# A two-layer hybrid mixer and MoE block on one core: shorter context columns, states and convolutions ahead of the second attention, expert loads and other work issued in another order

## Chip, core and metric

The kernel runs on one core of a Trainium2 chip, in one launch. The metric is device time in microseconds: the median of three runs is 1903.09 us (1900.08 to 1904.02). All tensors are float32.

## What is computed

Two layers work on 256 latent tokens (`x`) and 256 context tokens (`ctx`) of width 1024, 512 rows in four blocks of 128 (blocks 0 and 1 are latent, 2 and 3 context). Cut to what matters here:

```
for i in range(2):
    mod  = silu(c) @ w_ada[i] + b_ada[i];  modc = silu(c_ctx) @ w_ada[i] + b_ada[i]
    hx, hc = rms_norm(x)*(1+mod[1])+mod[0],  rms_norm(xc)*(1+modc[1])+modc[0]
    q, k, v, z, xbc, dt, hy = split(h @ w_in[i])          # for both streams
    att  = sliding-window attention of x on x and ctx (8 heads), ctx on ctx
    ssd  = scan in both directions; the context's last state starts the latent scan
    hyena = short convolution, then two long convolutions (as DFT matmuls) with gates
    x  = x  + mod[2]  * (merge(att, ssd, hyena) @ w_out[i])
    xc = xc + modc[2] * (the same for ctx)                 # only in layer 0
    layer 0: dense SwiGLU of both streams;  layer 1: top-2 of 8 experts, x only
return x
```

In the last layer the context gives keys, values and the scan's states, but no output of its own: its q, its z (the gate of the scan's output) and its C (by which the scan's output is read) are not used.

## The kernel before, in words

Each engine has its own program, written out by hand: TensorE (PE) from line 524, SyncE (SP, all DMA issues), GpSimd (POOL, the rsqrt of norms), ScalarE (ACT) and VectorE (DVE). They meet at counted semaphores. PE results go to two rings of three PSUM banks: `V`, emptied by DVE, and `S`, emptied by ACT. A ring is used strictly in order, so PE's `open()` waits until the bank's result of three openings ago has been taken; `drained()` waits for all. What an engine does next is what stands next in its program.

Order of the work: `start_modulation` (L607: modulation tiles 0 to 3 and the long-convolution filter), `first_projections` of layer 0 (L667; from the hyena products on, PE alternates `hy_product`, `ssd_scores`, `ada_products`, `ssd_outputs`, `ssd_grams`), `attention(0)` (L802), `output(0)`, the dense FFN (`ffn_jobs`, L1140), then `second_projections` (L722), `attention(1)`, `output(1)` (L958), `route` (L988), and the eight experts (`expert_job`, L1026).

- **Attention** goes by units, a unit being one head of one block (32 in layer 0, 16 in layer 1), in a software pipeline: in iteration `i` PE makes the scores of unit `i` (L821), transposes the probabilities of `i-1` (L831) and multiplies by V for `i-2` (L844); DVE masks and takes the maximum (L2087), ACT does the exponential. Into the iterations are sown, by tables: the short convolutions of hyena (DVE, L2166 to L2169, channel `i` in iteration `i`), their transposes (L917), the long convolutions (`HY_FWD` L931, `HY_SPEC`, `HY_INV` L942), and in layer 1 the scan (`scan(i)`): in iterations 0 to 3 a weighing (DVE `weigh`), a matmul (`states`, L874), a copy (`take_states`, L1880), then `carry_states`; later `ssd_scores`, `ssd_grams`, `ssd_outputs`.
- `y_told_at` says at the end of which iteration DVE tells that a block of the merged output is complete (L2120); PE then transposes it (`turn_y`, L626), ACT and DVE copy the halves (`take_y`, L2134), and the product with `w_out` follows: in layer 0 in quarters inside the attention (`X_TURNS`, `X_QUARTERS`), in layer 1 behind it.
- **SSD of layer 0**: DVE runs, for block `b`: `turn_keys`, `ssd_mix`, `ssd_decays` of `b+1` (takes the bank of `ssd_scores`), a modulation sum, `ssd_sums`. ACT copies the hyena product `ch`, a modulation tile, then takes the exponentials of the decays of block `ch`.
- **Route**: logits of both blocks (one bank), the top two on DVE, then the weights of both choices (with an exponential on ACT), positions and counts, then the gather matrix of expert 0; meanwhile PE transposes the normed rows back (L994).
- **Experts**: each expert has six chunks (five of 512 columns, one of 256) of gate, up and down weights; a full chunk is 6.29 MB (1024 x 512 x 4 B, three times), an expert 34.6 MB, all eight 276.8 MB. Three slots hold a chunk each: chunk `s` is in slot `s % 3`. SP loads a slot's upper rows when PE has used those of three chunks ago (`upper_used`), its lower rows when that chunk's products are done (`gu_full`), its down rows after `down_used`. Expert 0 and the even ones run with 96 rows a chunk, the odd ones with 64. Behind the last `w_out` tile SP waits until it is used (`sp.wait_ge(*tile_done[own[-1][0]])`, L1341), and then loads the router and the chunks in order. Slot 2 lies over `HT`, in which the normed rows for the router stood.

Of the kernel before, what the change touches and what calls it, by code (L numbers as in the profile page):

```python
# [11 lines left out]
P = 128  # L12
# [30 lines left out]
MSLOTS = 3  # L43
MSLOT = 12288
# [97 lines left out]
def hybrid_block(nc, A, out):  # L142
    with ExitStack() as ctx:
# [26 lines left out]
        ht = HT.rearrange("p (k t) -> p k t", k=KD)  # L170
        gates = [GATE[:, :].rearrange("p (g s d) -> p g s d", g=2, s=2),
# [338 lines left out]
        X_TURNS = {19: 0, 20: 1}  # L510
        X_QUARTERS = {21: (0, 0), 23: (0, 1), 24: (1, 0), 26: (1, 1), 27: (0, 2), 29: (0, 3), 30: (1, 2), 32: (1, 3)}
        assert all(i > y_told_at(0, b) - 1 for i, b in X_TURNS.items())
# [3 lines left out]
        SCAN_STATES, SCAN_SEG, SCAN_GRAM, SCAN_OUT, SCAN_NORM = [0, 1, 2, 3], [4, 6], [5, 7], [6, 8], 9  # L516
# [9 lines left out]
        def _(pe):  # L526
# [49 lines left out]
            def ada_products(layer, t):  # L576
# [8 lines left out]
                home = 0 if t in FIRST_TILES else 2 if t in LATE_TILES else 4  # L585
# [17 lines left out]
            def start_modulation():  # L603

                filter_stage(0, 0)
                ada_products(0, 0)
                ada_products(0, 1)  # L607
                ada_sums()
                filter_stage(0, 1)
                ada_products(0, 2)  # L610
                ada_sums()
                filter_stage(0, 2)
                ada_products(0, 3)
                ada_sums()
                ada_sums()
# [13 lines left out]
            def xbc_products(layer):  # L629
# [41 lines left out]
            def first_projections(layer=0):  # L671
# [32 lines left out]
                ssd_scores(layer, 2)  # L704
# [21 lines left out]
            def second_projections():  # L726
# [29 lines left out]
                for ch in range(3, 6):  # L756
                    hy_product(1, w, ch)
                tile_ends(S)

            def scan(i):  # L760

                if i in SCAN_STATES:
                    states(1, i)
# [26 lines left out]
            def x_rows_out(i):  # L790

                if i in X_TURNS:
# [1903 lines left out]
```

## Time and profile before

| | |
|---|---|
| Median of three runs | 1903.09 us |
| The profiled execution, its own time | 1905.59 us |
| Its span, first to last instruction | 1903.8 us |
| Mean granted TensorE clock | 0.958 |
| Busy: PE / DVE / ACT / POOL | 1791.8 / 551.0 / 257.3 / 32.9 us |
| HBM read | 434.92 MB |

The profiled execution stands 2.5 us above the median, and 1.8 us of its time lie outside the span. A clock of 1.00 is 2.4 GHz, 0.50 is 1.2 GHz. A timeline row gives start, duration, engine, line, operation, out<-in, shapes, how many instructions were merged, and in brackets the idle time before it and what ended it.

### The profile page before, as it was taken

To read this page: it belongs to the slowest core of one execution; us is meant where nothing else is said; L and a number is where in the kernel's file an instruction comes from. 1 tells how busy PE (TensorE), PEld (TensorE's weight loads), DVE (VectorE), ACT (ScalarE), POOL (GpSimd) and SP (SyncE) were. 2 spreads that over 40 slices of the span, in tenths; PEclk is the share of its full clock that TensorE was granted. 3 is DMA by queue.
4 is the path that set the end of the run, shared out by engine and by line. 5 is a ranking of instruction groups with operands and counts; after the bars stand their busy time and mean duration, and the time that the engine had idled before them with its cause. 6 is when DMAs were issued, how large, how long until landed. Compare 5 with 4: busy or idle time off the path is not lost.

```text
span 1903.8 us, 21751 instructions
## 1 busy us (share of the span) xinstructions
PE 1791.8 (94%) x9206; PEld 998.0 (52%) x9206; DVE 551.0 (29%) x1367; ACT 257.3 (14%) x592; POOL 32.9 (2%) x44
## 2 busy tenths in 40 slices
PE   5999799788999999999999978999999989998997
PEld 2454454564777777777656555444434333443442
DVE  2206566553332244210223862222010110101012
ACT  1221133222000000000022321101101000110010
POOL 0001000000000000000010000000000000000000
PEclk7999889899999999999999788899999989999999
DMA  9221242133755578553302013999999999999997
GB/s 335 106 77 62 104 177 88 45 105 117 236 200 198 166 263 298 202 177 100 122 34 78 1 43 126 394 388 394 390 393 388 387 394 390 393 386 393 387 394 262
DMA packets 227089, 437.46 MB, mean 230 GB/s; under 512 B 9640, under 2 KB 79656, under 8 KB 226856
## 3 DMA queue, kind: packets, MB, share of 16 engines
q1 hardware_dynamic: 226984, 435.99, 63.3%
q8 instruction: 75, 1.23, 0.3%
q14 instruction: 30, 0.25, 0.0%
HBM read 434.92 MB, written 1.05 MB: 229 GB/s over the span
## 4 chain that ended last, share of the span: by engine, by line
PE 73%; SPq 16%; DVE 5%; DMA 3%; issue 2%; ACT 1%; POOL 0%; POOLq 0%; DVEq 0%; ACTq 0%
PE bank L1147 16%; SPq L1362 13%; PE bank L546 12%; PE bank L1160 8%; PE bank L1035 7%; PE bank L1091 4%; PE bank L1042 3%; PE bank L643 3%; SPq L1372 3%; DMA mem<-in_moe_w_down 2%; PE bank L821 2%; PE bank L1098 2%; PE bank L661 2%; PE bank L844 1%; PE bank L582 1%
## 5 line engine op out<-in xcount | busy, mean ns | idle before, releaser
L1035 PE MATMUL bank<-mem,X 128*64 128x512 f32 (+1 forms) x1536 | 318.9, 562 | 0.7 <-ACT X L1452 0.7
L1147 PE MATMUL bank<-mem 128*128 128x256 f32 x1408 | 313.2, 381 | 1.5 <-ACT mem L1452 1.5
L1147 PEld LDWEIGHTS bank<-mem 128*128 128x128 f32 x1408 | 267.6, 191 | 50.8 <-issue 14.4
L546 PE MATMUL bank<-mem 128*128 128x512 f32 (+1 forms) x608 | 225.1, 528 | 3.1 <-ACT mem L1452 2.9
L1452 ACT ACTIVATE mem<-bank 128x512 f32<-128x512 f32 (+3 forms) x208 | 97.1, 481 | 750.8 <-PE bank L1147 446.6
L1035 PEld LDWEIGHTS bank<-mem,X 128*64 128x64 f32 x1536 | 104.5, 137 | 178.8 <-issue 170.4
L546 PEld LDWEIGHTS bank<-mem 128*128 128x128 f32 x608 | 116.5, 195 | 102.8 <-issue 94.3
L1757 DVE TENSOR_TENSOR GATE<-GATE,bank 128x256 f32<-128x256 f32 (+1 forms) x72 | 23.9, 359 | 483.0 <-ACT GATE L1452 483.0
L1160 PE MATMUL bank<-mem 128*128 128x512 f32 x352 | 158.1, 592 | 0.0
L1091 PE MATMUL bank<-mem,GATE 128*64 128x512 f32 x640 | 144.6, 594 | 1.0 <-DMA mem<-in_moe_w_down 1.0
L1452 ACT ACTIVATE GATE<-bank 128x256 f32<-128x256 f32 (+2 forms) x120 | 41.3, 372 | 534.4 <-PE bank L1035 372.7
L1160 PEld LDWEIGHTS bank<-mem 128*128 128x128 f32 x352 | 66.9, 190 | 65.8 <-issue 63.6
L1091 PEld LDWEIGHTS bank<-mem,GATE 128*64 128x64 f32 x640 | 45.2, 137 | 89.0 <-issue 86.7
L1042 PE MATMUL bank<-mem,X 128*32 128x256 f32 x1408 | 87.8, 380 | 0.0
L2470 DVE SCALAR_TENSOR_TENSOR Y<-mem,small,Y 128x512 f32<-128x512 f32 x112 | 84.1, 751 | 3.5
L1757 DVE TENSOR_TENSOR mem<-mem,bank 128x256 f32<-128x256 f32 (+1 forms) x64 | 27.5, 437 | 169.1 <-ACT mem L1452 160.8
L643 PE MATMUL bank<-mem 128*128 128x512 f32 x128 | 70.7, 645 | 1.9 <-ACT mem L1452 1.9
L1042 PEld LDWEIGHTS bank<-mem,X 128*32 128x32 f32 x1408 | 46.7, 110 | 47.4 <-issue 17.8
L1757 DVE TENSOR_TENSOR small<-bank,mem 128x8 f32<-128x8 f32 (+1 forms) x24 | 4.0, 166 | 187.3 <-PE bank L644 77.6
L821 PE MATMUL bank<-mem 64*128 64x512 f32 (+1 forms) x96 | 51.6, 622 | 1.7 <-DVE small L2087 0.6
L1415 POOL TENSOR_TENSOR small<-small 128x1 f32<-128x1 f32 (+4 forms) x30 | 31.9, 1065 | 1142.2 <-DVE small L1754 1142.1
L1757 DVE TENSOR_TENSOR mem<-mem 128x512 f32<-128x512 f32 (+3 forms) x88 | 46.9, 548 | 1.5
(231 smaller groups left out, 1404.6 us busy)
## 6 DMA issues: line engine op xcount, KB each, us to landing
mem<-in_moe_w_gate SPq DMA_DIRECT2D x80, 1024.0 KB, 15.1
mem<-in_moe_w_up SPq DMA_DIRECT2D x80, 1024.0 KB, 14.8
mem<-in_moe_w_down SPq DMA_DIRECT2D x40, 2048.0 KB, 16.6
mem<-in_w_ada SPq DMA_DIRECT2D x24, 1024.0 KB, 5.9
mem<-in_w_ada SPq DMA_DIRECT2D x10, 2048.0 KB, 8.1
mem<-in_ffn_w_gate SPq DMA_DIRECT2D x20, 1024.0 KB, 5.5
mem<-in_ffn_w_up SPq DMA_DIRECT2D x20, 1024.0 KB, 8.1
mem<-in_ffn_w_down SPq DMA_DIRECT2D x20, 1024.0 KB, 10.0
```

Of the source, the lines that this page charges most:

```text
L546: last = mm(o, lhsT(k), rhs(k), start=(k == 0), stop=(k == KD - 1))
L643: last = mm(o[:, :], ht[:, k, b * P:b * P + P], w[:, k, :], start=k == 0, stop=k == KD - 1)
L821: V.close(mm(o[:, 0:hi - lo], qt[64 * g:64 * g + 64, j, b * P:b * P + P], kt[64 * g:64 * g + 64, lo:hi]))
L1035: last = mm(o[64 * h:64 * h + 64, 0:n], xe[:, k, 0:64], gu[:, k, :, n // 2 * h:n // 2 * h + n // 2], start=k == 0, stop=k == KD - 1)
L1042: last = mm(bank[3][32 * q:32 * q + 32, 0:2 * P], xe[:, k, 64:ROWS], gu[:, k, :, P * q:P * q + P], start=k == 0, stop=k == KD - 1)
L1091: last = mm(bank[half][64 * half:64 * half + 64, :], mat[s][:, at64:at64 + 64], w, **ends(f))
L1147: last = mm(TILE_BANKS[n % 3][:, 256 * w:256 * w + 256], gu[:, k, w, f * P:f * P + P], ht[:, k, 256 * J:256 * J + 256], k == 0, k == KD - 1)
L1160: last = mm(bank[2 * b + half][:, :], at[n % 2][:, b * P:b * P + P], dn[:, f, half * 512:half * 512 + 512], s == 0 and f == 0, s == STEPS - 1)
L1362: sp.dma_start(mgu[i][:, k0:k0 + 4, x, 0:n], w[k0 * P:(k0 + 4) * P, lo:lo + n].rearrange("(k p) f -> p k f", p=P)).then_inc((upper_in, low ...
L1452: return nc.scalar.activation(o, i, func, **kw)
L1757: return v.tensor_tensor(o, a, b, op)
L2470: ins = v.scalar_tensor_tensor(out=a, in0=w, scalar=scale, in1=a, op0=ALU.mult, op1=ALU.add)
```

## The change

In layer 1 (the second) the context's z columns and its C channel are not computed; the states and four short convolutions go ahead of the attention, the long convolutions come four units (the second one three) sooner, and the scan's other steps too; output block 0 is turned inside the attention; the last product has block 0's transposes inside it, logits go block by block, the normed rows for the router stand in `GATE` (`hx`) and no longer in `HT`; expert weights load from the moment both output blocks are told, with chunk 0 in slot 1 and chunk 1 in slot 0. In layer 0 the first transposes are done in halves around modulation tile 3, two hyena products stand ahead of the scan's scores, and the turns of blocks 0 and 1 are one and two iterations later. ACT follows the new order in its own program. Core of the diff:

```diff
+SLOT_OF = [1, 0, 2]
...
-        HY_FWD = [[(7, 8), (12, 13)], [(7, 8), (12, 13)]]
-        HY_SPEC = [[(8, 9), (13, 14)], [(8, 9), (13, 14)]]
-        HY_INV = [[(10, 11), (15, 16)], [(10, 11), (15, 16)]]
-        HY_NORM = [[17, 18], [16, 17]]
+        HY_CONV = [{i: [i] for i in range(6)}, {0: [4], 1: [5]}]
+        HY_TURN = [{i + 1: [i] for i in range(6)}, {0: [0, 1], 1: [2, 3], 2: [4, 5]}]
+        HY_FWD = [[(7, 8), (12, 13)], [(3, 4), (9, 10)]]
+        HY_SPEC = [[(8, 9), (13, 14)], [(4, 5), (10, 11)]]
+        HY_INV = [[(10, 11), (15, 16)], [(7, 8), (12, 13)]]
+        HY_NORM = [[17, 19], [13, 14]]
...
-        X_TURNS = {19: 0, 20: 1}
+        Y_TURNS = [{20: 0, 22: 1}, {15: 0}]
-        SCAN_STATES, SCAN_SEG, SCAN_GRAM, SCAN_OUT, SCAN_NORM = [0, 1, 2, 3], [4, 6], [5, 7], [6, 8], 9
+        SCAN_SEG, SCAN_GRAM, SCAN_OUT, SCAN_NORM = [0, 3], [1, 5], [2, 6], 7
...
@@ PE, start_modulation (layer 0)
                 ada_sums()
                 filter_stage(0, 1)
+                ada_sums()
                 ada_products(0, 2)
                 ada_sums()
+                for b in range(2):
+                    c.hear(xn_ready)
+                    turn_half(b, 0, S)
+                ada_products(0, 3)
+                for b in range(2, NB):
+                    c.hear(xn_ready)
+                    turn_half(b, 0, S)
+                ada_sums()
+                for b in range(NB):
+                    turn_half(b, 1, V)
                 filter_stage(0, 2)
-                ada_products(0, 3)
-                ada_sums()
-                ada_sums()
...
@@ PE, xbc_products and kvz_block
-                    S.close(over_k(o[:, :], lambda k: w[:, k, ch * P:ch * P + P], lambda k: ht[:, k, :]))
+                    n = NTOK if layer == 0 or ch < 3 else SEQ
+                    S.close(over_k(o[:, 0:n], lambda k: w[:, k, ch * P:ch * P + P], lambda k: ht[:, k, 0:n]))
...
+                n = 512 if b in blocks_out(layer) else 256
                 for k in range(KD):
-                    last = mm(o[:, :], ht[:, k, b * P:b * P + P], w[:, k, :], start=k == 0, stop=k == KD - 1)
+                    last = mm(o[:, 0:n], ht[:, k, b * P:b * P + P], w[:, k, 0:n], start=k == 0, stop=k == KD - 1)
...
@@ PE, first_projections (layer 0)
                 ssd_outputs(layer, 0)
                 ssd_grams(layer, 1)
-                ssd_scores(layer, 2)
                 w = tile(384)
                 hy_product(layer, w, 3)
+                ssd_scores(layer, 2)
                 ada_products(0, LATE_TILES[1])
                 ada_sums()
                 ssd_outputs(layer, 1)
                 ssd_grams(layer, 2)
+                hy_product(layer, w, 4)
                 ssd_scores(layer, 3)
-                hy_product(layer, w, 4)
...
@@ PE, second_projections
                 turn_qk(1)
                 w = tile(384)
-                for ch in range(3, 6):
-                    hy_product(1, w, ch)
+                states(1, 0)
+                hy_product(1, w, 3)
+                states(1, 1)
+                hy_product(1, w, 4)
+                states(1, 2)
+                hy_product(1, w, 5)
+                states(1, 3)
...
@@ PE, output(1)
-                turn_y(0)
-                turn_y(1)
                 w0 = tile(512)
                 product(w0, 0)
+                turn_y(1)
                 product(w0, 1)
                 w1 = tile(512)
                 product(w1, 0)
-                product(w1, 1)
-                to_features(xn, [0, 1], xn_ready)
+                last_product(w1)
+                logits(0)
+                to_features(xn, [1], xn_ready)
+                logits(1)
...
@@ SP, layer 1, behind the last w_out tile and c.hear(y_ready, 2)
-                sp.wait_ge(*tile_done[own[-1][0]])
...
+                        if e == 0:
+                            rows_loads(0, 0, 0, wg, wu)
+                            rows_loads(0, 0, 1, wg, wu)
+                            down_loads(0, 0, wd)
+                            sp.wait_ge(*tile_done[own[-2][0]])
+                            rows_loads(0, 1, 0, wg, wu)
+                            down_loads(0, 1, wd)
+                            rows_loads(0, 2, 0, wg, wu)
+                            sp.wait_ge(*tile_done[own[-1][0]])
+                            rows_loads(0, 1, 1, wg, wu)
+                            rows_loads(0, 2, 1, wg, wu)
+                            sp.wait_ge(x_ready, NB + 2)
+                            down_loads(0, 2, wd)
+                        for s in range(MSLOTS if e == 0 else 0, MSTEPS):
...
@@ DVE, second_projections, behind decay_sums(1)
+                take_keys()
+                dve.wait_ge(a_free, marks["xsb", 1])
+                for b in range(NB):
+                    weigh(1, b)
+                    convolve_hy(1, b)
+                    take_states(1, b)
+                carry_states(1)
...
@@ DVE, attention: the telling of y stands ahead of the attention's norm
+                    for b in blocks_out(layer):
+                        if i == y_told_at(layer, b):
+                            dve.sem_inc(y_ready, 1)
                     for b in blocks_out(layer):
                         if i == att_norm_at(layer, b):
...
-                    if layer == 0 and i in X_TURNS:
-                        take_y(X_TURNS[i])
+                    if i in Y_TURNS[layer]:
+                        take_y(Y_TURNS[layer][i])
...
@@ DVE, expert 0: positions and gather first, then counts and the weights of the two choices
                     route()
                     build_gather(0, 0, 0.0)
+                    sizes_and_weights()
```

## Rows read from the trace of the kernel before

**Rows 1.** Windows: stretch, us, PE, PEld, DVE, ACT, POOL, clock, DMA, GB/s.
```profile
185.00:251.40 66.40, 51.22 (x266) 29.47 (x265) 35.71 (x113) 9.53 (x16) 1.01 (x1) 0.87 0.41 145
1046.90:1144.00 97.10, 82.28 (x396) 57.27 (x397) 71.75 (x212) 30.74 (x71) 4.48 (x5) 0.83 0.06 22
1144.00:1171.90 27.90, 27.90 (x66) 12.35 (x65) 5.75 (x9) 1.15 (x3) 0.55 (x1) 0.98 0.00 0
1171.90:1201.40 29.50, 21.76 (x107) 20.81 (x105) 15.71 (x67) 7.84 (x17) 0.55 (x1) 0.60 0.99 356
1201.40:1885.30 683.90, 664.33 (x4738) 268.94 (x4738) 83.72 (x240) 59.71 (x158) 0.00 (x0) 0.99 1.04 390
```

**Rows 2.** PE in order of time, expert stage: starts of experts 0, 1, 2, a wait.
```profile
1201.41 3.65 PE L1035 MATMUL bank<-mem,X 128*64 128x512 f32 x16 [0.69 <-ACT X L1452]
...
1300.10 7.09 PE L1035 MATMUL bank<-mem,X 128*64 128x512 f32 x32
...
1367.46 3.60 PE L1035 MATMUL bank<-mem,X 128*64 128x512 f32 x16
...
1543.41 3.68 PE L1091 MATMUL bank<-mem 128*64 128x512 f32 x8 [9.11 <-DMA mem<-in_moe_w_down]
```

**Rows 3.** SP in order of time: DMA issues of expert weights.
```profile
1172.64 0.58 SPq L1362 DMA_DIRECT2D mem<-in_moe_w_gate  x1
...
1303.93 0.37 SPq L1362 DMA_DIRECT2D mem<-in_moe_w_gate  x1
```

**Rows 4.** PE in order of time, first products of layer 0.
```profile
54.15 8.42 PE L546 MATMUL bank<-mem 128*128 128x512 f32 x19 [2.86 <-ACT mem L1452]
```

**Rows 5.** PE in order of time, scan of layer 0.
```profile
178.07 7.03 PE L546 MATMUL bank<-mem 128*128 128x512 f32 x16
...
190.02 1.16 PE L880 MATMUL bank<-const_b,small 128*128 128x128 f32 x8 [0.89 <-DVE Y L1757]
197.94 2.07 PE L880 MATMUL bank<-mem,small 128*128 128x128 f32 x8 [6.76 <-DVE mem L1757]
199.80 8.59 PE L546 MATMUL bank<-mem 128*128 128x512 f32 x16
...
219.41 2.07 PE L880 MATMUL bank<-mem,small 128*128 128x128 f32 x8 [3.97 <-DVE mem L1757]
221.28 8.09 PE L546 MATMUL bank<-mem 128*128 128x512 f32 x16
```

**Rows 6.** DVE in order of time, the same stretch.
```profile
211.27 0.17 DVE L1757 TENSOR_TENSOR small<-bank,mem 128x8 f32<-128x8 f32 x1 [10.09 <-PE bank L596]
```

**Rows 7.** PE in order of time, attention of layer 0: turn of block 0.
```profile
356.35 1.97 PE L626 MATMUL bank<-const_b,Y 128*128 128x128 f32 x8 [7.85 <-DVEq L2120]
...
362.55 3.72 PE L546 MATMUL bank<-mem 128*128 128x256 f32 x16
```

**Rows 8.** PE in order of time, projections of layer 1.
```profile
989.06 1.10 PE L643 MATMUL bank<-mem 128*128 128x512 f32 x2
...
1030.90 3.72 PE L546 MATMUL bank<-mem 128*128 128x256 f32 x16
```

**Rows 9.** DVE by line, attention of layer 1: busy us, mean ns; idle.
```profile
L2087 DVE CUSTOM_DVE_ANT_0 mem<-bank,mem 128x512 f32<-128x512 f32 x16 | 11.0, 689 | 18.6 <-PE bank L821 18.3
...
L1757 DVE TENSOR_TENSOR Y<-mem,small 128x256 f32<-128x256 f32 x8 | 3.0, 418 | 0.0
...
L2167 DVE SCALAR_TENSOR_TENSOR mem<-mem 128x256 f32<-128x256 f32 x6 | 2.9, 485 | 0.2
...
L1880 DVE COPY X<-bank 128x256 f32<-128x256 f32 x6 | 2.4, 422 | 3.2 <-PE bank L874 3.2
```

**Rows 10.** PE in order of time, end of layer 1's attention to the logits.
```profile
1140.05 1.97 PE L626 MATMUL bank<-const_b,Y 128*128 128x128 f32 x8 [7.64 <-DVEq L2120]
...
1176.54 1.97 PE L626 MATMUL bank<-const_b,Y 128*128 128x128 f32 x8 [3.52 <-DVE Y L1821]
1180.01 6.97 PE L546 MATMUL bank<-small,mem 128*128 128x8 f32 x32 [1.51 <-ACT mem L1452]
```

More of the change, by code:

```diff
@@ L923, in hyena @@
                             continue
-                        if m == 0 and order == 0:
+                        if m == 0:
                             pe.wait_ge(a_free, marks["hturned", layer, 5])
@@ L945, in hyena, with last_product @@
                         V.close(last)
+            def last_product(w):
+                pe.wait_ge(a_free, turned_y[1][0])
+                pe.wait_ge(v_free, turned_y[1][1])
+                lower, upper, o = S.open(), V.open(), V.open()
+                featured[0] = S.n, V.n - 1
+                for k in range(KD):
+                    if k == 6:
+                        c.hear(xn_ready)
+                        for r, turned_to, k0 in ((S, lower, 0), (V, upper, 4)):
+                            for q in range(4):
+                                lo = (k0 + q) * P
+                                last = nc.tensor.transpose(turned_to[:, q * P:q * P + P], xn[:, 0, lo:lo + P], ident)
+                            r.close(last)
+                    last = mm(o[:, :], ht[:, k, P:2 * P], w[:, k, :], start=k == 0, stop=k == KD - 1)
+                V.close(last)
+                tile_ends(V)
             def output(layer):
@@ L1467, in squares, with features @@
                     c.done()
-            def features(layer, blocks, wh):
+            def features(layer, blocks, wh, told=False):
                 coef = coefs[layer]
                 for b in blocks:
-                    if b == 0 or (layer == 1 and b == 2):
+                    if not told and (b == 0 or (layer == 1 and b == 2)):
                         c.hear(coef_ready)
@@ L1476, in features @@
                     for k in range(4):
-                        last = f(ht[:, k, b * P:b * P + P], o[:, k * P:k * P + P], ACT.Identity,
+                        last = f((hx if (layer, wh) == (1, 2) else ht)[:, k, b * P:b * P + P],
+                                 o[:, k * P:k * P + P], ACT.Identity,
                                  scale=coef[:, wh + 1, k, s:s + 1], bias=coef[:, wh, k, s:s + 1])
@@ L1502, in silu @@
                     c.hear(conv_ready)
-                    c.tell(f(xbcs[:, ch, :], conv[:, ch % 2, :], ACT.Silu), xbc_ready)
+                    n = NTOK if layer == 0 or ch < 3 else SEQ
+                    c.tell(f(xbcs[:, ch, 0:n], conv[:, ch % 2, 0:n], ACT.Silu), xbc_ready)
                 def kvz(b):
@@ L1628, in hyena @@
                 nb, n = 2 * ns, SEQ * ns
-                if 1 <= i <= 6:
-                    ch = i - 1
+                for ch in HY_TURN[layer].get(i, []):
                     take_copy(hyu[:, 0:nb, ch * P:ch * P + P],
@@ L1813, in scales, with half_scale @@
                 c.done()
+            def half_scale(half):
+                c.done()
+                x = coefs[0][:, 1, 4 * half:4 * half + 4, :]
+                link(v.tensor_scalar(x, x, 1.0, None, ALU.add))
+                ins = tt(x, x, bc(feat[:, F_N1 + 4 * half:F_N1 + 4 * half + 4], 2), ALU.mult)
+                if half == 0:
+                    c.tell(ins, coef_ready)
+                    c.done()
+                else:
+                    link(ins)
             def normalize(layer, blocks):
@@ L2076, in attention @@
                 c.done()
+            def attention(layer):
+                nb = len(blocks_out(layer))
+                if layer == 0:
+                    take_keys()
                 us = units(layer)
@@ L2117, in attention @@
                         scan(i)
-                    for b in blocks_out(layer):
-                        if i == y_told_at(layer, b):
-                            dve.sem_inc(y_ready, 1)
-                    if layer == 0 and i in X_TURNS:
-                        take_y(X_TURNS[i])
+                    if i in Y_TURNS[layer]:
+                        take_y(Y_TURNS[layer][i])
                     if layer == 0 and i in X_QUARTERS:
```

176 lines of the change are left out of this document (93 added, 83 removed).

## The prediction

> **What bounds the kernel now.** I read the windows by stage first, then each engine in order of time, and the waits last. The longest stage is the experts: there the DMA engines are busy without a pause (share 1.04, 390 GB/s) while PE is at work for 664 of 684 us [rows 1]. Which of the two bounds is told by their paces. PE needs 98.7 us for an expert with 96 rows and 67.4 us for one with 64, 166.1 us a pair [rows 2]; a pair's weights are 69.2 MB, 177 us at 390 GB/s. So PE gets ahead of the weights, and its first wait of size for a load, 9.11 us, comes at 1543, behind its second pair [rows 2]. From there the stream sets the end. All weights are 276.8 MB, 710 us; the stream starts at 1172.64 [rows 3], 28.8 us ahead of PE's first expert at 1201.41 [rows 2], which I call p.
>
> In the first expert it is the other way round: three slots hold 18.9 MB, 48 us of stream, and each refill waits until PE frees a slot. SP's issue at 1303.93, p + 102.5 [rows 3], is of that kind. So what the stream may have done by then is fixed by PE's own steps.
>
> Before p there are no loads to speak of in layer two (shares 0.06 and 0.00 [rows 1]); chains of PE, DVE and ACT set the time there. A wait of PE in layer one or two therefore counts in full, if nothing takes its place, and a shift of p is a shift of the end.
>
> **The change, part by part.** Gains are positive, in microseconds of the profiled execution.
>
> *Start of layer 0.* PE waits 2.86 for ACT's features before its first products [rows 4]. Half-wise transposes let the lower halves be finished earlier; DVE's upper halves still come last. Gain at most the wait, loss at most an added pair of bank hand-overs: -1 to 2.9; I take 0.9, a third, as one of two engines is relieved.
>
> *Scan of layer 0.* PE has two holes, 6.76 and 3.97, both for DVE's decays, and 0.89 ahead of the scores each time [rows 5]. With the hyena product of 7.03 ahead of the scores, the product fills the hole. Behind it the clock falls: the same product takes 8.59 and 8.09 right after the holes, 2.62 more than two of 7.03, and the second half of the scores 2.07 where the first takes 1.16, twice 0.91 [rows 5]. Sum 10.7 + 1.8 + 2.6 + 1.8 = 16.9; less 1.0, my estimate for the gram's bank, which `hy_product` now takes sooner from the ring. 16.0. DVE is not what then bounds: it waits 10.09 for PE in the same stretch, for a modulation sum queued on PE behind the product [rows 6], and is busy only 35.7 of 66.4 [rows 1]. ACT's copy of the product stands behind the decays of the next block in its order, and is wanted only three openings later. Low end 5, if only the small hole and what follows it go; high end 17.
>
> *Attention of layer 0.* PE stands 7.85 at the turn of block 0, until DVE tells it; the product follows at 362.55 [rows 7]. One iteration later the wait is filled by scores and transposes, but DVE's list up to there is the same and one maximum longer, so the product comes when it came. Then the other block's turn stands ahead of it. I take -0.6; bounds -2 and 3 (at most 7.85).
>
> *Left-out columns.* A chain of 16 instructions takes 7.03 at 512 columns [rows 5] and 3.72 at 256 [rows 8]: 3.3 less. The C channel is one such chain, the two context blocks of kvz two: 9.9. There the step is 1.10 with an 8-column product in between [rows 8], so I bound it by 5 and 10.3. By the Trainium skill, "TensorE: Matmul & The Clock Gate", LDWEIGHTS (loading the stationary operand), a load takes its columns over 1.2 in nanoseconds, 107 for 128, however few columns move: were the four loads of a step bare, it would be 0.47 + 0.43 against 1.10, the gain of kvz 3.2 and not 6.6, and the sum 3.4 smaller. In 3.72 for 16 the trace shows no bare load.
>
> *Attention and output of layer two.* In this attention DVE is busy 71.75 of 97.1, and PE 82.3 at a clock of 0.83 [rows 1]; DVE waits 18.6 for scores [rows 9], PE 7.64 for DVE at its end [rows 10]: they wait for each other, iteration by iteration. Moved ahead are four convolutions of three passes of up to 485 ns (5.5), the weighing (3.0), the states' copies (2.4) [rows 9], and the carry, eight passes of 422 ns by the copies' price (3.4): 14.3 of DVE. With them go 3.2 of waits for the states [rows 9]. Both blocks are now told some 95 after the attention's start (the turn stands 93 behind it [rows 1, 10] and block 1 follows by 2); then 95 - 14.3 - 3.2 = 78. What they cost in front: four rounds of weighing 0.76, convolution 1.4, copy 0.6 and matmul with hand-over 0.9, 14.6, and 1.4 for the keys' copies; so attention starts 16 behind the last turn of q and k, and not 10.9 (three hyena products [rows 8] stand there now and then lie beside it). PE is done with the units 3.5 before block 1 is told; block 0 is turned by then, its product fills that gap. Four products are 27.9 [rows 1], turn and copies 1.7, block 0's transposes inside the last one 1.0. From the turn of q and k the products end at 16 + 74.5 + 30.6 = 121, today at 10.9 + 125 = 136 [rows 1]: 14.8 gained. Bounds 0 (all of it paid back in front) and 20 (the front hidden beside the hyena products).
>
> *Tail to the first expert.* 29.5 at a clock of 0.60 [rows 1]. Block 0's transposes leave it (1.0), half of the logits' 6.97 [rows 10] lie beside block 1's norm (3.5), and the weights of the two choices stand behind the gather (0.85, five small DVE operations of some 0.17 [rows 6]); less 0.4 for a second bank. 4.7. PE's waits here, 3.52 and 1.51 [rows 10], stay. Bounds 1 and 8. POOL's rsqrts stay in their order and are single (0.55 busy [rows 1]).
>
> *Expert loads.* SP has the router and chunks queued behind `y_ready` and three waits on tiles and x; the two w_out tiles are issued ahead, so nothing else stands behind these waits. The stream can start some 51 before p; 48 us later the slots are full, and it stands until PE's first use of an upper half, 5 behind p. By p + 102.5 the old stream had moved 29.5 x 356 + 102.5 x 390 = 50.5 MB [rows 1], 8.0 chunks; the new one, held by PE, 8.2. So the early start gives about 1, no more. Bounds 2 and, if loads for slots in another order make PE wait in expert 0, -8.
>
> Sum: 0.9 + 16.0 - 0.6 + 9.9 + 14.8 + 4.7 + 1.0 = 46.7. The profiled execution, 1905.59 with 1.8 outside its span of 1903.8, stands 2.5 above the median; it would come to 1858.9, the median to 1903.09 - 46.7 = 1856.4. All low ends together give 0, all high ends 63, 1840.
>
> **The rivals.**
>
> A: the scan of layer 0 keeps its hole. If DVE's or ACT's decays come as much later as the product lies ahead, some 12 of 16 are lost: 1868. For it: the wait's releaser is DVE [rows 5], and DVE's 35.7 is the sum of a chain in turns with ACT. Against: DVE stands 10.09 for PE [rows 6].
>
> B: the attention of layer two is no shorter overall. The front-loaded block is serial, DVE to PE to DVE with nothing else ready, and the attention keeps its pace of ACT's exponentials and PE. Then 14.8 is lost: 1871. Against: DVE's 71.75 is the longest after PE at its reduced clock [rows 1]. A and B together: 1883.
>
> D: the earlier stream counts in full: PE of the first expert does not gate it, and the lead of 28.8 grows to 48: 19 more, 1837. Against: [rows 3].
>
> C, the other sign: PE's clock stays at its lower level, 1.2 GHz, from the attention of layer two to the first expert. PE's work there at the upper level is 82.28 x 0.83 + 27.9 x 0.98 + 21.76 x 0.60 = 109 [rows 1]; my forecast gives the stretch 130 from the attention's first score. At the lower level throughout PE alone needs 218: 88 more, 1944. It decides, against my other gains, where the stretch passes 177, that is below a mean clock of 0.61 (today's mean by busy time is 0.82). For it: the clock is 0.60 in the tail [rows 1], and a hole of 6.76 took it down in the scan: 8.59 for 7.03 [rows 5]; the new front part is a series of short matmuls with holes between. Against: 0.83 and 0.98 in the stages before [rows 1], where the holes are as many and the hyena products now lie among them. The Trainium skill, "TensorE: Matmul & The Clock Gate", Part 1, has it that the slow state is the default and activity releases it; by that rule the front part would start slow, and the trace's slow product after the hole agrees. It is the same case.
>
> No part shows at all, because each is hidden by a later wait: 1903. Only the stream could hide them, and it starts with y, so it moves with them.
>
> **How the numbers follow.** Forecast 0.62 (some 1848 to 1864), A 0.12, B 0.11, A and B 0.04, D 0.05, C 0.04, none 0.02. 1856.4 is the likeliest case. The range, 1845 to 1877, takes in the forecast, A and B, and leaves out about 0.15 to 0.2 with the ends of the forecast's own bounds. A measurement of this kernel can tell 0.2%, 3.8 us, from no change: faster 0.94, same 0.02, slower 0.04.
>
> **What the changed profile would show.** Scan: the product of channel 3 directly behind the grams, scores of block 2 behind it without a hole of 6.76, product times near 7.03, and the end of the stage some 16 sooner. Projections of layer two: a 256-column step near 0.7. Front: four rounds of weighing, convolution and copy ahead of the first score, which is some 16 behind the turn of q and k; DVE's busy time in the attention near 57; both blocks told some 78 after its start. SP: first expert load some 50 ahead of PE's first expert, which stands near 1155 in the span; a pause of the DMA around it; 390 GB/s after it; the last loads near 1838. I am wrong if the first expert comes sooner and the end does not follow, if the end moves by more than the first expert, if a wait of over 5 for DVE stays in the scan, or if the four rounds take over 25.

## The result and the profile after

The changed kernel takes 1885.09 us in the median (1883.93 to 1889.5), against 1903.55 before in the same comparison: ratio 0.9908, 95% interval 0.9894 to 0.9923. It is faster by 18 us, where 46.7 were forecast and 1877 was the slow end of the range. The profiled execution has a span of 1882.1, 21.7 below that of before; the parts below are taken from these two. That is 3.2 more than the medians differ by: the profiled execution before stands above its median, the one after below.

First the windows of the changed kernel: the context's two kvz blocks, the xbc products up to the sums behind them, the new front part (from the last turn of q and k to the first score), the attention's units, the w_out products, the tail, and the first expert in two halves (columns as in [rows 1]).

```profile
955.70:974.90 19.20, 19.16 (x64) 16.57 (x65) 3.54 (x7) 0.38 (x1) 4.39 (x2) 0.54 0.00 1
974.90:1000.40 25.50, 25.50 (x67) 12.82 (x67) 18.00 (x43) 9.21 (x13) 1.90 (x2) 0.95 0.19 63
1016.50:1032.80 16.30, 14.08 (x58) 10.62 (x57) 10.75 (x30) 2.68 (x5) 0.00 (x0) 1.00 0.34 129
1032.80:1123.60 90.80, 82.71 (x381) 59.59 (x382) 58.97 (x181) 28.52 (x69) 3.38 (x4) 0.79 0.07 24
1123.40:1154.50 31.10, 29.69 (x83) 13.81 (x82) 9.42 (x18) 3.25 (x7) 1.10 (x2) 1.00 0.88 321
1154.50:1180.50 26.00, 19.52 (x99) 18.76 (x99) 13.06 (x57) 6.33 (x13) 0.54 (x1) 0.61 0.92 345
1180.50:1231.50 51.00, 49.69 (x439) 19.79 (x443) 5.37 (x26) 4.41 (x10) 0.00 (x0) 1.00 0.79 278
1231.50:1283.00 51.50, 51.50 (x442) 22.98 (x436) 14.84 (x77) 5.54 (x15) 0.00 (x0) 1.00 0.96 353
```

The same two stretches before, context blocks and units:

```profile
973.30:992.30 19.00, 18.97 (x64) 10.52 (x65) 3.54 (x7) 0.38 (x1) 4.39 (x2) 0.91 0.00 0
1046.90:1132.40 85.50, 78.55 (x380) 53.96 (x380) 63.95 (x193) 29.55 (x69) 1.36 (x2) 0.86 0.00 1
```

The clock column is the news. It is 0.54 in the context blocks, where the profile has PE busy without a pause, and was 0.91; it is 0.79 in the attention's units and was 0.86. In the units PE is busy 82.7 of 90.8 us: at 0.79 that is, as an estimate, 65 us of work at 2.4 GHz. DVE is down to 59.0, near the 57 forecast, and PE's waits in the units come to 4.6 us for DVE and 3.4 for ACT.

PE in order of time in the changed kernel: scan and first score of layer one; the first, third and last step of the context blocks; the front; units of the attention.

```profile
189.03 7.13 PE L556 MATMUL bank<-mem 128*128 128x512 f32 x16
196.00 1.05 PE L910 MATMUL bank<-const_b,small 128*128 128x128 f32 x8
197.90 1.16 PE L910 MATMUL bank<-mem,small 128*128 128x128 f32 x8 [0.85 <-DVE mem L1820]
...
234.88 1.95 PE L852 MATMUL bank<-mem 64*128 64x512 f32 x4 [0.43 <-DVE mem L2150]
...
955.74 0.67 PE L671 MATMUL bank<-mem 128*128 128x256 f32 x2 [1.91 <-ACT mem L1511]
...
957.04 1.19 PE L671 MATMUL bank<-mem 128*128 128x256 f32 x2
...
973.67 1.20 PE L671 MATMUL bank<-mem 128*128 128x256 f32 x2
...
1017.84 1.10 PE L904 MATMUL bank<-Y,mem 128*128 128x512 f32 x2 [1.33 <-DVE Y L1820]
...
1032.77 1.09 PE L852 MATMUL bank<-mem 64*128 64x512 f32 x2 [0.90 <-issue]
...
1037.01 1.12 PE L852 MATMUL bank<-mem 64*128 64x512 f32 x2 [0.77 <-DVE small L2167]
...
1039.65 0.48 PE L918 MATMUL bank<-mem 64*128 64x128 f32 x2 [0.46 <-DVE GATE L1991]
1040.69 0.48 PE L918 MATMUL bank<-mem 64*128 64x128 f32 x2 [0.55 <-DVE GATE L1991]
...
1049.49 2.07 PE L852 MATMUL bank<-mem 64*128 64x512 f32 x2
...
1070.14 1.55 PE L929 MATMUL bank<-X,mem 64*128 64x128 f32 x8 [1.94 <-DVE mem L1820]
...
1073.52 2.07 PE L852 MATMUL bank<-mem 64*128 64x512 f32 x2
...
1085.12 1.12 PE L852 MATMUL bank<-mem 64*128 64x512 f32 x2
...
1099.26 0.66 PE L861 MATMUL bank<-const_b,mem 128*128 128x128 f32 x4 [2.03 <-ACT mem L1511]
```

Three things are to be seen. In the scan the hole of 6.76 [rows 5] is 0.85 and the product takes 7.13. In the context blocks the same pair of products takes 0.67 in the first two steps and then 1.2, to the last step. In the attention the scores take 1.12 or 2.07, the same instructions at either level of the clock; the slow stretches stand behind a row of waits of 0.5 to 0.8 near 1037 to 1041, behind one of 1.94 for DVE at 1070, and behind one of 2.03 for ACT at 1099.

The balance against before, stage by stage, from first instructions of the stages on PE (positive is gained):

| Stage | Forecast | Measured |
|---|---|---|
| Start of layer one's projections (54.15 to 52.38) | 0.9 | 1.8 |
| Scan, to the first score (197.2 to 182.5 long) | 16.0 | 14.7 |
| Attention of layer one and its output, to the FFN (214.6 to 213.3) | -0.6 | 1.4 |
| FFN and first projections of layer two | 0 | -0.3 |
| Context's kvz and xbc (19.0 + 27.6 to 19.2 + 25.4) | 9.9 | 1.9 |
| Last turn of q and k to the last w_out product (136.1 to 138.0) | 14.8 | -1.9 |
| Tail to the first expert (29.3 to 26.0) | 4.7 | 3.3 |
| First expert to the end (702.4 to 701.6) | 1.0 | 0.8 |
| Sum | 46.7 | 21.7 |

All but two lines agree within 2 us. The two that don't, the columns and the attention of layer two, hold 24.7 of the missing 25.0. Two of the agreements say little. The 1.8 of the first line is gone 7 us later: PE's first products run at a clock of 0.76, where it was 1.00, and from 59.80 (59.83 before) on both kernels are level. Counted from there, the start gave nothing and the scan 16.5. And layer one's attention took 7.7 us longer in another execution of the same kernel, as the repeat below shows, so that its 1.4 is no test of the forecast.

### The profile page after: what moved, and what is told of

Same layout as the page of the kernel before. It is cut to its first block, busy times and chain, and to the rows that moved or that the text cites. A ratio compares the mean times of both kernels' runs of the same rounds, so it can differ in the third digit from the quotient of the medians.

```text
span 1882.1 us, 21753 instructions
## 1 busy us (share of the span) xinstructions
PE 1792.3 (95%) x9206; PEld 1009.5 (54%) x9206; DVE 550.2 (29%) x1370; ACT 255.7 (14%) x592; POOL 32.2 (2%) x44
## 4 chain that ended last, share of the span: by engine, by line
PE 76%; SPq 14%; DVE 5%; DMA 3%; issue 2%; ACT 1%; POOL 0%; POOLq 0%; DVEq 0%; ACTq 0%
PE bank L1197 16%; PE bank L556 11%; SPq L1410 11%; PE bank L1085 9%; PE bank L1210 8%; PE bank L1141 5%; PE bank L1092 3%; PE bank L671 3%; SPq L1418 2%; PE bank L852 2%; PE bank L1148 2%; PE bank L689 2%; DMA mem<-in_moe_w_down 1%; DVE mem L1820 1%; PE bank L874 1%
## 5 line engine op out<-in xcount | busy, mean ns | idle before, releaser
L1197 PEld LDWEIGHTS bank<-mem 128*128 128x128 f32 x1408 | 267.9, 191 | 50.9 <-issue 14.3
L556 PE MATMUL bank<-mem 128*128 128x512 f32 (+1 forms) x592 | 214.4, 519 | 6.9 <-DVE mem L2214 4.2
L1210 PE MATMUL bank<-mem 128*128 128x512 f32 x352 | 158.1, 592 | 0.0
L2567 DVE SCALAR_TENSOR_TENSOR Y<-mem,small,Y 128x512 f32<-128x512 f32 x112 | 84.1, 751 | 3.5
L1092 PEld LDWEIGHTS bank<-mem,X 128*32 128x32 f32 x1408 | 46.7, 110 | 47.4 <-issue 17.8
L671 PE MATMUL bank<-mem 128*128 128x512 f32 (+1 forms) x128 | 70.0, 641 | 1.9 <-ACT mem L1511 1.9
L1820 DVE TENSOR_TENSOR small<-bank,mem 128x8 f32<-128x8 f32 (+1 forms) x24 | 4.0, 165 | 174.5 <-PE bank L672 77.9
L1511 ACT ACTIVATE mem<-mem,small 128x512 f32<-128x512 f32 (+1 forms) x48 | 31.2, 650 | 124.5 <-DVE small L2171 124.5
## 6 DMA issues: line engine op xcount, KB each, us to landing
mem<-in_moe_w_up SPq DMA_DIRECT2D x80, 1024.0 KB, 14.7
```

Source lines behind the costliest of these rows:

```text
L556: last = mm(o, lhsT(k), rhs(k), start=(k == 0), stop=(k == KD - 1))
L671: last = mm(o[:, 0:n], ht[:, k, b * P:b * P + P], w[:, k, 0:n], start=k == 0, stop=k == KD - 1)
L1092: last = mm(bank[3][32 * q:32 * q + 32, 0:2 * P], xe[:, k, 64:ROWS], gu[:, k, :, P * q:P * q + P], start=k == 0, stop=k == KD - 1)
L1197: last = mm(TILE_BANKS[n % 3][:, 256 * w:256 * w + 256], gu[:, k, w, f * P:f * P + P], ht[:, k, 256 * J:256 * J + 256], k == 0, k == KD - 1)
L1210: last = mm(bank[2 * b + half][:, :], at[n % 2][:, b * P:b * P + P], dn[:, f, half * 512:half * 512 + 512], s == 0 and f == 0, s == STEPS - 1)
L1511: return nc.scalar.activation(o, i, func, **kw)
```

## The experiments

Theory: both missing terms were eaten by PE's clock, which stood at 1.2 GHz over stretches where the forecast had it at 2.4. Rival: the terms were wrong for another reason (loads, order, waits), and the clock is a sign of it. "Changed kernel" in the expectations is the one after the change. Ratios are to the kernel before.

**The columns.** The context's chains at full width again:

```diff
-                n = 512 if b in blocks_out(layer) else 256
+                n = 512
```

> Edit: in layer two the context's kvz chains run over all 512 columns again (the z columns are computed and not used); all else as in the changed kernel. Theory (clock): the halved chains ran at 1.2 GHz and the full ones will be back at 2.4 GHz after some steps, so two blocks take 19.0 us as in the kernel before against 19.2, the xbc products behind them 24 us against 25.4: time within 2 us of the changed kernel. Rival (the halved columns saved their 6.6 us and it was lost elsewhere): 5 to 7 us slower.

And the 8-column products out of the step:

```diff
                 for k in range(KD):
                     last = mm(o[:, 0:n], ...)
+                for k in range(KD):
                     dt_last = mm(d[:, 0:8], ...)
```

> Edit: in each kvz block of both layers the eight 8-column products stand behind the eight wide steps, not one behind each. Theory (clock): the stretch of narrow products between 256-column ones is what keeps the clock at its lower level in layer two's context blocks; apart, the 256-column chain runs at 2.4 GHz after a start and the two blocks take 12 to 15 us, not 19.2: 4 to 7 us faster. Rival (the clock stays low whatever the order, because of the wait of 1.91 us ahead): 18 to 20 us for the two blocks, no change within 2 us. For the blocks that were at 2.4 GHz before, no change within 1 us.

At full width the two blocks took 18.98 us and the xbc products 24.1, 43.1 together against 44.6 halved. The blocks in this run:

```profile
965.80:984.80 19.00, 18.96 (x64) 10.51 (x65) 3.55 (x7) 0.38 (x1) 4.39 (x2) 0.91 0.00 1
```

The stretch behind, up to the first score, took 34.1 instead of 32.4, so that in sum twice the columns cost nothing. Half of the expectation missed all the same: the whole took 1893.47 (0.9938), 8 us above the changed kernel. In the profiled execution those 8 us lie ahead of the edit, in layer one's attention and output (221.0 against 213.3 in the changed kernel's profile); two of the six executions took 1885.9 and 1887.0. What that is shows in the repeat below.

With the products apart the blocks took 12.15 and xbc 24.1, the whole 1878.74 (0.9870, interval 0.9856 to 0.9885), all as expected. PE in order of time in that run:

```profile
958.24 5.38 PE L671 MATMUL bank<-mem 128*128 128x256 f32 x16 [1.91 <-ACT mem L1512]
963.45 1.85 PE L673 MATMUL bank<-mem 128*128 128x8 f32 x16
965.15 3.70 PE L671 MATMUL bank<-mem 128*128 128x256 f32 x16
968.69 1.85 PE L673 MATMUL bank<-mem 128*128 128x8 f32 x16
970.39 24.30 PE L556 MATMUL bank<-mem 128*128 128x512 f32 x64
```

The same wait of 1.91 stands ahead. The first chain of 256 columns still has a slow part (5.38), the second has none (3.70). So the clock falls behind this wait in either form; what differs is whether it comes back. That the wait is what lets it fall is not shown, as no run takes it away. Blocks and xbc are 10.2 us shorter here than before the change (36.3 for 46.5), where 9.9 were forecast: at the upper clock the size of the term was right. Of this, 1.7 goes again in the stretch behind, 34.1 as at full width.

A later run, meant for the expert loads, showed that this is not certain either. Its code is the changed kernel's up to those loads, and PE had, in order of time:

```profile
957.95 0.67 PE L671 MATMUL bank<-mem 128*128 128x256 f32 x2 [1.91 <-ACT mem L1512]
...
961.70 1.20 PE L671 MATMUL bank<-mem 128*128 128x256 f32 x2
...
962.89 0.68 PE L671 MATMUL bank<-mem 128*128 128x256 f32 x2
...
968.78 0.68 PE L671 MATMUL bank<-mem 128*128 128x256 f32 x2
```

Here the interleaved form fell and came back after three slow steps, 12.1 us in all. So I repeated the changed kernel:

> Edit: none, the changed kernel once more. In the run loads_late, whose code is the same up to the expert loads, the two context blocks took 12.1 us and not 19.2, so the low clock there is no certain thing. Theory (a state that each execution may or may not fall into): context blocks 12 or 19 us, nothing between; the whole 1877 to 1890 us. Rival (19.2 is what this code takes and loads_late an exception of its chip): 19 us again.

19.5 us, 1885.26 in the median. Over all profiled executions with the halved, interleaved form the blocks took 19.2, 19.2, 19.4, 19.2, 19.5 and once 12.1; with the products apart 12.2 in all four. One code, then, with two outcomes, of which the interleaved form mostly meets the longer. The repeat's profile also had the 221.0 of layer one, and its six times fall into two groups, 1884.4 to 1885.6 and 1890.9 to 1891.2. Layer one's attention and output, first in the changed kernel's profile, then in the repeat's:

```profile
235.00:448.10 213.10, 193.07 (x804) 114.11 (x805) 116.30 (x280) 63.84 (x154) 8.04 (x10) 0.93 0.25 85
235.50:456.50 221.00, 200.95 (x805) 117.43 (x805) 116.25 (x280) 63.95 (x154) 8.05 (x10) 0.89 0.24 82
```

The instructions and the busy time of DVE and ACT are the same; PE is busy longer, at a lower clock. So this stage has two lengths as well. Where a run's median stands some 7 us above what its stretch would give, this may be why; only the profiled executions show it.

**The attention.** One overwritten product of 512 columns an iteration, ahead of the wait for the probabilities:

```diff
+                        o = S.open()
+                        if layer == 1 and i <= 13:
+                            mm(o[:, :], ident, dft["dft_c"][:, :, :])
                         c.hear(p_ready)
-                        o = S.open()
                         for x in range((hi - lo) // P):
```

> Edit: in layer two's attention, iterations 1 to 13, one more product of 128x128 by 128x512 (two passes, 0.9 us at full clock) whose result is overwritten, ahead of PE's wait for the probabilities. 13 of them add 11 to 12 us of PE work at 2.4 GHz. Theory (the clock's low stretches cost the attention 17 us): the granted clock of the attention rises from 0.79 to over 0.9, and the added work is paid back at least by half: attention 85 to 96 us against 90.7. Rival (PE is paced by waits for DVE and ACT, the clock is only a sign of it): clock still near 0.8, attention 100 us or more, or, if the filler fits into the waits, unchanged with the waits gone.

The scan's steps two units later:

```diff
-SCAN_SEG, SCAN_GRAM, SCAN_OUT, SCAN_NORM = [0, 3], [1, 5], [2, 6], 7
+SCAN_SEG, SCAN_GRAM, SCAN_OUT, SCAN_NORM = [2, 5], [3, 7], [4, 8], 9
```

> Edit: in layer two's attention the scan's scores, grams and outputs stand two units later (SCAN_SEG, SCAN_GRAM, SCAN_OUT, SCAN_NORM = [2, 5], [3, 7], [4, 8], 9), as all else in the changed kernel. Theory (small waits for DVE start the low clock: four of 0.5 to 0.8 us at the attention's start while DVE carries the states): these four go, the clock falls later or not in the first 20 us, attention 3 to 8 us shorter. Rival (what stands in the iterations, not the waits, sets the clock): attention within 2 us of 90.7.

Windows of the units, first of the run with the added products, then of that with the later scan:

```profile
1035.10:1116.00 80.90, 77.46 (x407) 52.44 (x408) 59.01 (x181) 28.57 (x69) 3.39 (x4) 1.00 0.08 27
```

```profile
1034.00:1118.00 84.00, 75.01 (x381) 53.29 (x382) 59.10 (x181) 28.41 (x70) 3.39 (x4) 0.88 0.07 26
```

Twenty-six instructions more (13 products of two), and the stretch is 9.9 us shorter, below the 85 to 96 expected: the clock is 1.00 instead of 0.79, and PE is busy 77.5 us with the added work where it was 82.7 without. The whole takes 1876.26 (0.9875). No account by waits gives that; added work can only lengthen a chain whose clock is fixed. The edit also has PE open its bank ahead of its wait for the probabilities, in all iterations; by itself that is not it, as the first of the combined versions below has it too, at a clock of 0.89. Nor is it chance: from the last turn of q and k to the last w_out product, six executions with the changed kernel's attention took 137.8 to 139.2, and two with the thirteen products and the scan in the same place 128.0 and 128.1.

The later scan, which removes the four waits near 1037 to 1041 and adds no work, brings the clock to 0.88 and the units to 84.0, the whole to 1877.89 (0.9868): the 3 to 8 us shorter that were expected. But the clock did not stay up in the first 20 us, as the theory had it. Its waits for ACT's exponentials are longer, 6.9 us in all. PE in order of time there:

```profile
1039.37 0.66 PE L861 MATMUL bank<-const_b,mem 128*128 128x128 f32 x4 [2.60 <-ACT mem L1511]
...
1040.60 2.07 PE L852 MATMUL bank<-mem 64*128 64x512 f32 x2
...
1068.38 0.66 PE L861 MATMUL bank<-const_b,mem 128*128 128x128 f32 x4 [1.62 <-ACT mem L1511]
...
1072.33 1.12 PE L852 MATMUL bank<-mem 64*128 64x512 f32 x2 [0.16 <-DVE mem L1820]
```

Behind the wait of 2.60 the scores take 2.07, behind the one of 1.62 they do not. That the clock costs the time is shown; which wait brings a fall is not.

Does the front-loading then pay at all? The same added products in the order before the change:

> Edit: the kernel before the change, with the same overwritten product in iterations 1 to 13 of layer two's attention as in the run filler. It gives the old order of the attention at the upper clock. From the last turn of q and k to the end of the last w_out product the kernel before takes 136.1 us, the changed one 138.0, the changed one with the filler 128.1. If front-loading pays at equal clock (my prediction's reason, DVE's work moved out), the old order with filler takes 134 us or more, 6 or more above 128.1; if it does not (the front gives back what the attention saves), 126 to 131 us. Time of the whole kernel 1895 to 1903 us.

From the last turn of q and k to the last w_out product it took 136.7 us, before 136.1. The whole took 1905.78 (1.0018), above the 1895 to 1903 expected: the old order gains nothing by the added products. Its units, and PE's longest wait, from the waits of that run (total, times, longest):

```profile
1044.10:1130.60 86.50, 82.88 (x406) 53.28 (x406) 63.82 (x193) 29.63 (x69) 1.36 (x2) 0.94 0.00 1
```

```profile
PE bank L626 <- DVEq L2122: 7.6, 1, 7.6
```

The 7.6 us at the turn of block 0 are those of [rows 10], unchanged. The new order with the added products takes 128.1 (16.2 front, 80.9, 30.9), 8.6 less. So with the same added work the new order of layer two is worth 8.6; 14.8 were forecast, and -1.9 came. The clock is not the same on both sides, 0.94 and 1.00: at 1.00 the old units' 82.9 us of busy time would be 77.9 by an estimate, so up to 5 of the 8.6 may still be the clock.

**Layer one's order.** The scores ahead of the product again:

```diff
+                ssd_scores(layer, 2)
                 w = tile(384)
                 hy_product(layer, w, 3)
...
-                ssd_scores(layer, 2)
...
+                ssd_scores(layer, 3)
                 hy_product(layer, w, 4)
-                ssd_scores(layer, 3)
```

> Edit: in layer one the two hyena products stand behind the scan's scores again (the order before the change), all else as in the changed kernel. Prediction's step: PE's holes of 6.8 and 4.0 us for DVE's decays come back and the product behind them is slow; from the first xbc product to the attention's first score 196 to 198 us, against 182.5 in the changed kernel; 13 to 16 us slower as a whole. Rival (other edits of layer one brought part of it): under 10 us slower.

The stage took 200.1 us against 182.5, the whole 1903.08 (1.000, interval 0.999 to 1.001): the order of these two pairs alone is worth 18 us, more than the 13 to 16 expected, and as much as the whole change nets. PE in order of time in that run:

```profile
198.90 2.08 PE L910 MATMUL bank<-mem,small 128*128 128x128 f32 x8 [6.76 <-DVE mem L1820]
200.77 8.87 PE L556 MATMUL bank<-mem 128*128 128x512 f32 x16
```

The hole is back at 6.76, and the product behind it is at 8.87 for 7.13: the clock over it is 0.79, so that part of it ran slow.

**Expert loads.** The wait for the last w_out product back ahead of the first load:

```diff
+                            sp.wait_ge(*tile_done[own[-1][0]])
                             rows_loads(0, 0, 0, wg, wu)
```

> Edit: SP waits for the last w_out product again before the first load of expert weights, all else as in the changed kernel. Prediction's step (PE of the first expert gates the stream, an early start gives 1 us): the end comes 0 to 3 us later behind PE's first expert. Rival (the lead counts in full): 15 us or more slower; the stretch from the first expert to the end grows from 701.6 to over 715 us.

From the first expert to the end 704.8 us against 701.6: 3.2, just over the 0 to 3 expected and far from the 13 of the rival. The whole took 1889.38 (0.9940), 4 us above the changed kernel. How PE's first expert holds the stream is in the windows of the changed kernel above: the stream that came early stands for part of the first expert (shares 0.79 and 0.96), and without the early start it runs through. The first half of the first expert in this run:

```profile
1176.00:1227.00 51.00, 49.69 (x439) 19.77 (x443) 5.35 (x26) 4.41 (x10) 0.00 (x0) 1.00 1.04 391
```

**Together.** Three versions with the two repairs combined. First with the later scan and an added product only where waits had been seen:

> Edit: the changed kernel with the 8-column products apart (as in dt_apart), the scan two units later (as in scan_later) and the overwritten 512-column product only in iterations 1, 7 and 12 of layer two's attention, where the run of scan_later left PE waits of 2.6, 1.6 and 2.2 us for ACT's exponentials. Theory (the clock falls after such waits and stays down over the narrow products behind them): context blocks 12.2 and xbc 24.1 us as in dt_apart; the granted clock of the attention above 0.95 and PE's units in 74 to 79 us, against 84.0 with the scan later alone and 90.8 in the changed kernel: about 1862 us. Rival (the gains are not additive, the waits themselves bound): units 82 us or more, 1869 us or more.

The whole took 1869.57 (0.9810; 1861.44 to 1880.31), where about 1862 were expected. The profiled execution is the slowest of the five, 1880.31, and layer one's attention and output stand in it at their longer length, 221.1. Its units:

```profile
1036.50:1119.00 82.50, 77.26 (x387) 53.84 (x388) 59.17 (x181) 28.42 (x69) 3.38 (x4) 0.89 0.08 26
```

In this execution the forecast missed: the clock fell in the first iterations in spite of the added product there, and once more behind a wait of 1.10 after the last one. But two of the others took 1861.4 and 1862.5, the shortest times of all that ran, at a mean clock of 0.972 against 0.958. What their units took no profile shows; filling the seen waits does not hold the clock in every execution, and that is all that can be said. Then all thirteen:

> Edit: the changed kernel with the 8-column products apart and the overwritten product in iterations 1 to 13 (dt_apart and filler together). Theory (both losses are the clock's, in separate stretches, and add up): context blocks 12.2, xbc 24.1, units 80.9 us, layer two 18 us shorter than in the changed kernel, the whole 1866 to 1870 us, or up to 8 more where layer one's attention comes in its longer form. Rival (a better clock in one stretch costs it in the next, or dt_apart's gain was chance): 1874 us or more with context blocks of 19 us.

> Edit: as apart_fill13, and the scan two units later. Theory: the filler in every iteration holds the clock (three were not enough: 0.89 in the run apart_later_fill3, where it fell in the first iterations and after iteration 12); units 76 to 81 us, the whole 1862 to 1868 us. Rival (the late scan meets ACT's exponentials, waits of 6.9 us in scan_later, which the filler does not shorten): units over 82 us.

With the scan where the change put it: 1869.64 (0.9825, interval 0.9812 to 0.9839; 1868.04 to 1871.38), inside the 1866 to 1870 expected, the profile as the theory added it up:

```profile
958.60:970.70 12.10, 12.10 (x64) 10.77 (x65) 3.45 (x7) 1.86 (x3) 4.39 (x2) 0.86 0.04 5
1028.90:1109.80 80.90, 77.48 (x407) 52.46 (x408) 58.96 (x181) 28.53 (x69) 3.38 (x4) 1.00 0.08 27
```

With the later scan as well: units 84.1, the whole 1871.26 (1866.37 to 1879.21), missed. The profiled execution is one of the slower ones, 1876.11, again with layer one's attention long, 220.0. The units' length is the rival's, its reason is not: PE's waits for ACT's exponentials ahead of the transposes are down to 0.9 us in all, from 6.9. The clock is 0.94; it falls in the first iterations, out of which the later scan moves work, and the first two added products themselves ran slow. The units, and the first of these products in PE's order of time:

```profile
1032.20:1116.30 84.10, 81.42 (x407) 53.75 (x408) 59.13 (x181) 28.76 (x69) 3.38 (x4) 0.94 0.08 26
```

```profile
1035.11 2.07 PE L861 MATMUL bank<-mem,const_b 128*128 128x512 f32 x2
```

So the two remedies for the attention did not add in the execution that was profiled, nor in the median. What exactly starts that fall, behind a wait of only 0.9, stays open. The version with the products apart and thirteen added products is 15.6 us faster than the changed kernel in the same comparison, and its five times lie within 3.4 us.

## Why the prediction was wrong, step by step

- **Bound of the kernel, and p.** Held. A shift of p was a shift of the end: p came 20.9 sooner, the end 21.7. The early loads gave 0.8 where 1 was forecast, held by PE's first expert as described; taken away they cost 3.2.
- **Start of layer one.** Not shown. The first products came 1.8 sooner and had lost it 7 us later; in the later versions, which share this code, they started anywhere from 52.1 to 54.4.
- **Scan of layer one.** Held: 14.7 by the table, 16.5 with the lost start taken out, for 16.0, with the hole filled and DVE not the next bound. Rival A fell. Undone by itself it was worth 17.6 in its stage.
- **Attention of layer one.** -2.1 to the first turn of output (155.1 to 157.1 us), forecast -0.6; the output behind it gave 3.4 back, its products at 7.03 and 7.10 where they had been 8.7. Small, unforeseen in both halves, and less than the 7.7 by which two executions of one code differ here.
- **Left-out columns.** The step that failed first: "9.9" came from chains of the same form at 2.4 GHz [rows 5, 8], and the context blocks are of another form, a 256-column pair with an 8-column pair in each step, behind a wait. From the third step on they ran at 1.2 GHz, and half the columns at half the clock is the same time: 19.2 for 19.0. Of the 9.9 came 1.9, all of it in the xbc products. The mechanism of the saving is real: where the clock held (0.68 a pair, steps of 0.66 against 1.08), it was there, and the term measured 10.2 with the products apart. The sentence on bare loads was the wrong rival. By that rule of the Trainium skill ("TensorE: Matmul & The Clock Gate", LDWEIGHTS) a step would take an estimated 0.90 at the upper clock, and the measured 0.66 speaks against bare loads here.
- **Attention of layer two.** The step that cost most. "95 - 14.3 - 3.2 = 78" took DVE's list as the measure of the stretch. DVE did shrink (59.0 in the units), but the next bound was PE, and I had its figure in the same row, 82.3 busy [rows 1], at a clock that I let improve by itself: 65 us of work fit into 74.5 only at a mean clock of 0.88 or more, and at 0.79 they take 82.7. The front cost 5.4 as forecast (5.1); PE's units ended 90.8 behind the first score and not 74.5. With the clock held, the added work included, they end at 80.9. Of the 16.7 that are missing, 9.9 came back with the clock; the 6.4 between 80.9 and 74.5 hold the added products and whatever else I over-counted, and these runs do not part the two. Nor do they say why the clock stood lower in the new order (0.79) than in the old (0.86).
- **Tail.** 3.3 for 4.7, PE's waits at block 1's transposes and logits are 2.5 and 1.7 where they were 3.5 and 1.5 [rows 10], and the clock is 0.61.
- **Rivals.** What happened is B's outcome by C's mechanism, in a mild form. C was drawn as an all-or-nothing case (the clock low from the attention to the first expert, decided at a mean of 0.61) and put on the other side of zero; a partial loss, 0.79 in the units and 0.54 in the context blocks (which lie ahead of C's stretch), had no case, and so no price in the range. That is why 1885 lay outside it.

The Trainium skill, "TensorE: Matmul & The Clock Gate", A second HAM failure mode: psum-queue depth-cycling, tells of a kernel in which frequent small pauses between groups of matmuls let the clock swing. The attention's 0.79 with waits of 0.5 to 2.0, and its 1.00 with the added products, agree with it; the slow start behind a wait of 0.9 in the last version is not explained by it. The Trainium skill, "TensorE: Matmul & The Clock Gate", Part 1, has activity release the slow state; in the context blocks the profile has PE busy without a pause for 18 us, and it stayed slow, so there the measurement decides.

## What to carry to other kernels

When a change makes PE's instructions smaller or takes work from the engine that PE waits for, price PE's own busy time at both levels of its clock, from the granted clock of that stretch, and give the partial loss a case of its own. In this kernel the places to look at were narrow products sown between halved ones (0.54) and waits of 0.5 to 2.0 us in the attention (0.79); keeping the wide chains together and one overwritten product an iteration brought the time back. Try both before shortening anything else. And profile a kernel whose clock wavers more than once: one execution can show either outcome.

## What the runs showed that I had not expected

The same sixteen steps on PE, with the same wait ahead, took 19.2 us in most executions and 12.1 in one; set apart by width they took 12.2 each time. Work of no use shortened a stretch by 9.9 us. Thirteen added products held the clock at 1.00 with the scan where the change put it, in both versions that had them so; with the later scan neither three (0.89) nor thirteen (0.94) did in the executions profiled.
